# Second mixer's input units 0, 1 and 3 as split fp32r products in place of plain fp32 ones

**Profile.** One profiled execution on the slowest core, in us unless ns is written; L12 is line 12 of the kernel. 1 busy time (PEld: TensorE's weight loads), 2 busy tenths in 40 slices (PEclk: granted clock), 3 DMA queues, 4 the chain that ended last, 5 costly groups with the idle time before them and its releaser, 6 DMA issues. The chain is left out here.

```text
span 576.6 us, 5957 instructions; the slowest of 8 cores (574.4 to 576.6 us)
## 1 busy us (share of the span) xinstructions
PE 532.0 (92%) x2325; PEld 372.5 (65%) x2325; DVE 368.0 (64%) x417; ACT 293.8 (51%) x311; POOL 19.4 (3%) x45
## 2 busy tenths in 40 slices
PE   2999999999998997899999999999999979899872
PEld 2888888877886774488888877888885433333220
DVE  2698667663439788889898679999842852221103
ACT  3877454744247357187777559776722160231112
POOL 0000000000002000300000000000000001000000
PEclk9999999999998997999999999999999978999896
DMA  8999999664768674589999999999999999999991
GB/s 246 331 339 341 338 342 301 181 194 152 236 210 277 195 243 147 184 273 326 335 342 269 346 338 346 335 330 339 300 311 338 343 342 335 334 327 337 348 287 34
DMA packets 23675, 165.39 MB, mean 287 GB/s; under 512 B 2656, under 2 KB 2784, under 8 KB 4192
## 3 DMA queue, kind: packets, MB, share of 16 engines
q1 hardware_dynamic: 23488, 164.62, 87.2%
q10 hardware_dynamic: 160, 0.39, 0.2%
HBM read 164.74 MB, written 0.26 MB: 286 GB/s over the span
## 5 line engine op out<-in xcount | busy, mean ns | idle before, releaser
L787 DVE TENSOR_TENSOR w_low<-w_raw,w_hi 128x2048 fp32r<-128x2048 f32 (+1 forms) x108 | 236.0, 2228 | 54.2 <-ACT w_hi L506 54.1
L506 ACT CAST w_hi<-w_raw 128x2048 fp32r<-128x2048 f32 (+1 forms) x108 | 196.0, 1863 | 55.0 <-PE bank L1124 24.4
L1117 PE MATMUL bank<-w_hi,xh 128*128 128x512 f32 x256 | 101.6, 397 | 0.2 <-DVE w_low L787 0.2
L1119 PE MATMUL bank<-w_hi,xl 128*128 128x512 f32 x256 | 99.9, 390 | 0.0
L1118 PE MATMUL bank<-w_low,xh 128*128 128x512 f32 x256 | 99.8, 390 | 0.0
L1117 PEld LDWEIGHTS bank<-w_hi,xh 128*128 128x128 f32 x256 | 48.1, 188 | 10.7 <-DVE w_low L787 0.7
L1119 PEld LDWEIGHTS bank<-w_hi,xl 128*128 128x128 f32 x256 | 48.1, 188 | 10.3
L1118 PEld LDWEIGHTS bank<-w_low,xh 128*128 128x128 f32 x256 | 48.1, 188 | 9.5
L1117 PE MATMUL bank<-w_hi,acth 128*128 128x512 f32 x132 | 52.9, 401 | 1.1 <-DVE t_b L863 1.1
L1118 PE MATMUL bank<-w_low,acth 128*128 128x512 f32 x132 | 52.4, 397 | 0.0
L1119 PE MATMUL bank<-w_hi,actl 128*128 128x512 f32 x132 | 52.3, 396 | 0.0
(11 more groups left out here) (163 smaller groups left out, 516.0 us busy)
## 6 DMA issues: line engine op xcount, KB each, us to landing
w_raw<-in_stream SPq DMA_DIRECT2D x152, 1024.0 KB, 17.8
w_raw<-in_stream SPq DMA_DIRECT2D x8, 512.0 KB, 19.2
xa<-in_x_a SPq DMA_DIRECT2D x1, 512.0 KB, 5.1
xb<-in_x_b SPq DMA_DIRECT2D x1, 256.0 KB, 7.0
gfin<-in_g_final ACTq DMA_DIRECT2D x1, 256.0 KB, 9.4
out<-junk SPq DMA_DIRECT2D x1, 128.0 KB, 2.3
out<-junk ACTq DMA_DIRECT2D x1, 128.0 KB, 2.7
par<-in_par SPq DMA_DIRECT2D x1, 115.5 KB, 5.2
```

Source lines behind the costliest of these rows:

```text
L506: nc.scalar.copy(hi[:, i % HI_SLOTS, e], raw[n % RAW_SLOTS][:, e]).then_inc(hi_ready, 1)
L787: nc.vector.tensor_tensor(low[n % RAW_SLOTS][:, e], raw[n % RAW_SLOTS][:, e], hi[:, i % HI_SLOTS, e].bitcast(F32), ALU.subtract).then_inc( ...
L1117: nc.tensor.matmul(o, high, wh, start=first, stop=False)
L1119: return nc.tensor.matmul(o, lo, wh, start=False, stop=last)
```

**Starting point.**

- median of 3 runs: 580.05 us (579.63 to 599.38)
- profiled execution: its time, its span: 580.08 us, 576.6 us
- PE, DVE, ACT busy: 532.0, 368.0, 293.8 us
- weight stream, mean over the span: 287 GB/s
- mixer 1: its input units start, its last output unit ends: 436.10, 491.8 us
- mixer 1: VectorE's 60 convolution taps: 446.91 to 458.89 us
- mixer 1: scores read by VectorE: 465.48 us
- rounding of half a unit (ScalarE), its remainder (VectorE): 1863 ns, 2228 ns

**Computes.**

```python
for i in range(2):                                   # DEPTH
    h = rmsnorm(x, g_norm[i, 0])
    x = x + 0.5 * swiglu(h, w_ff_gate[i, 0], w_ff_up[i, 0], w_ff_down[i, 0])
    h = rmsnorm(x, g_norm[i, 1])
    u = h @ w_in[i]                                  # 1024 x 2048: the four input units
    y_attn = swa_sink_attention(q, k, v, sinks[i])   # slices of u; 8 heads, window 128
    z = u_ca * sigmoid(u_cg)
    y_conv = silu(layernorm(causal_dwconv(z, w_dw31[i]) + b_dw31[i]))
    y_sc = u_sb * causal_dwconv(u_sc * u_sx, w_sc3[i])
    y = concatenate([rms_normalize(y_attn), rms_normalize(y_conv), rms_normalize(y_sc)]) * g_grp[i]
    x = x + y @ w_out[i]
    h = rmsnorm(x, g_norm[i, 2])
    x = x + 0.5 * swiglu(h, w_ff_gate[i, 1], w_ff_up[i, 1], w_ff_down[i, 1])
return rmsnorm(x, g_final)
```

**Modification.** Three units move from direct to split.

```diff
-SPLIT_V = (0, 1, 2, 3)
+SPLIT_V = (0, 1, 2, 3, 4)
 ...
-DIRECT_IN = [(2,), (0, 1, 2, 3)]
+DIRECT_IN = [(2,), (2,)]
 DIRECT = ([UM[m] + i for m in range(2) for i in DIRECT_IN[m]] + [UM[m] + IN_UNITS + j for m in range(2) for j in range(2)]
 ...
```

**After the run.** Run time went up by 2.0%.

| | before | changed |
|---|---|---|
| median | 579.84 us (4 runs) | 596.33 us (4 runs, 591.48 to 604.92) |
| ratio | | 1.0197, 95% interval 1.0155 to 1.0238 |
| profiled execution: time, span of the slowest core | 580.08, 576.6 us | 591.48, 589.2 us |
| spans of cores 0 to 3 | 574.4, 575.5, 576.0, 576.3 us | 577.5, 579.4, 582.2, 579.2 us |
| spans of cores 4 to 7 | 576.0, 575.8, 576.6, 575.2 us | 588.8, 586.1, 589.2, 586.4 us |

The account below looks back on a forecast made before the run. The weight stream was taken to bound the end: a second mixer 3.5 to 7 us late, against 2 us of slack, idles the stream 2 to 5 us, all reaching the end: 580 + 3 = 583 us, range 579 to 588.

Parts of the forecast that it names:

- TensorE's saving buys nothing: Second mixer: split matmuls take 5.5 us a unit against 6.9; TensorE gains some 4 us over three units, none on the stream.
- the gate waits for unit 3: Second mixer: unit 3 lands at about 446 us, its rounding ends at 448, the gate comes at 451 instead of 444.3.
- the mixer ends 3.5 to 7 us late: Second mixer: scores come some 3.5 us later, and a probably halved clock adds another 3.3 us.
- half a clock: Second mixer: TensorE's wait of about 6 us probably halves its clock, as before the projection's 8 matmuls, adding 3.3 us.
- 2 us of slack are left: Second mixer's output slots: about 3.6 us of slack less about 2 us from issue to movement leaves the stream 2 us.
- the low clock is a matter of 3.3 us: Second mixer: the clock's cost is only the probable halving after TensorE's wait of about 6 us, 3.3 us.

**Why the prediction was wrong.**

**The main cause.** The changed kernel is slower (1.97% in the ratio, some 11 us) because its ScalarE and VectorE, in program order, must round and split the second mixer's input unit 3 before the convolution's sigmoid and gate, and that unit lands only at 443 to 449 us. The late gate holds up TensorE, the slots of the weight stream come back late, and the stream, which had run there with a share of 0.96 to 1.00, stands idle. On a chip where executions were found with all eight cores at a high clock (0.96 or more), the changed kernel took 592.3 us in its one such execution, beside 582.1 to 585.3 us in three of the kernel before. With the split products kept and only the sigmoid and gate put ahead of unit 3's rounding (the reordered kernel) it took 582.4 us, and with nothing split and only a wait added ahead of the sigmoid 591.1 and 594.2 us. So the late gate alone is worth some 7 to 10 us; the rest of the 11 us comes with a lower clock on some cores, of which the cause stays open.

**That TensorE's saving buys nothing: right.** It was predicted that a split unit takes 5.5 us (24 matmuls at 0.23 us) in place of 6.9 us, and that none of it reaches the end, since the stream is full. The 24 plain matmuls that stand in the prediction beside the 6.9 us are a slip: a plain unit has 16 records of 0.43 us. Unit 0 took 5.5 us on core 4 (436.9 to 442.4 us). The reordered kernel keeps all three savings and ends with the kernel before, its stream at a share of 0.99.

**That the gate waits for unit 3: right in kind, short in size.** Unit 3 was to land at 446 us by counting bytes back from the end, and the gate to come at 451 us. On the core that the prediction had looked at, the last half landed at 449.1 us and the gate ran at 453.5 us, 9.6 us later than before where 7 us were forecast. The count took the stream's mean rate over long stretches and had no allowance for it; on another core the rounding of that half began at 443.3 us, and the gate ran at 447.6 us. VectorE's remainder of that half, 2.3 us, was not in the sum; it ended at 453.35 us and the sigmoid at 452.8 us, so leaving it out cost 0.5 us. On a second chip the gate came 3.7 to 11.1 us later on four cores at a high clock than on the same cores with the gate put first.

**That the mixer ends 3.5 to 7 us late: the step that failed.** The scores were to come 3.5 us late, and half a clock in the projection to add 3.3 us. On cores 0 to 3, at a high clock, the scores were read 4.5, 6.6, 9.5 and 5.7 us later than before and the mixer's last addition began 3.8, 7.2, 9.2 and 6.2 us later. On cores 4 to 7 that addition began 9.4 to 13.9 us later. The half clock was met earlier than forecast, right behind the wait for the gate: the nine matmuls behind the transposes of z took 0.43 us each in place of 0.23 us, 1.8 us in all on core 6, more than the 1.4 us that a split unit saves. From a mixer that late the stream stood idle for 6.7 us on core 0 and 13.3 us on core 6 (there the low clock has a share in it), where 2 to 5 us were forecast, and the end moved by 7 to 10 us with every core at a high clock, where 3 us were forecast. This is a term of the right kind with too small a size, taken from one core while the time is that of the slowest of eight.

**That 2 us of slack are left: nearly right.** Cores 1, 2 and 3 ended 3.9, 6.2 and 2.9 us later with a mixer 7.2, 9.2 and 6.2 us late: 3.0 to 3.3 us were absorbed, and 0.7 us on core 0. The forecast of 3 us more for the whole time is what cores 0, 1 and 3 did (3.1, 3.9, 2.9 us), but the time is that of the slowest core.

**That the low clock is a matter of 3.3 us: failed too, on cores 4 to 7.** The forecast took only the half clock behind a pause, 8 matmuls in 6.63 us. On these cores the granted clock did come back to full after the late gate (8 matmul records in 3.43 us from 459.9 us on core 6), but between 462 and 465 us it fell to 0.81 on all four, and it was 0.81 from 490 us to TensorE's last matmul on core 6, neither of the two levels of 1.2 and 2.4 GHz but between them. From the scores to the mixer's last addition these cores took 27.8 to 29.0 us, cores 0 to 3 25.2 to 25.9 us. A unit of the last feed-forward took 4.20 us in place of 3.43 us. On core 6 TensorE then ran without a pause from 531 to 565 us, where it had idled 8.6 us for the stream, and these cores ended 10.3 to 12.8 us late. The Trainium skill, in "TensorE: Matmul & The Clock Gate", section "Seeing it yourself", knows such a third state: a peak-current limiter takes the clock to 13/16, 1.95 GHz. The 0.81 in this trace, and 3.43 / 4.20 = 0.82, agree with it.

**What stays open.** What brought the low clock to cores 4 to 7 in that execution isn't settled. Where the ratio was measured, three of the kernel before's four executions took 579.1 to 580.1 us, and each of the changed kernel's five had at least two cores at 0.941 or lower, which looks like a link. On the second chip there was none to see: cores at 0.938 or lower were in 4 of 7 executions of the kernel before and in 3 of 4 of the changed and of the reordered kernel. How the 11 us split on cores 4 to 7 is an estimate only: with 3 us of slack, scores 7.7 to 10.2 us late would by themselves have ended these cores some 5 to 7 us late, and the other 5 to 6 us would be the clock's.

**What to carry to other kernels.**

When an operation moves to an engine that runs in program order, look at what stands behind it in that engine's queue: here a prefetch-like rounding of the fourth unit stood ahead of the sigmoid of the first, harmless in the first mixer, where ScalarE rounded the unit without a wait and was ready for the sigmoid 2.5 us before TensorE was, and costly where the stream is only just ahead. A landing time counted back from a mean rate needs a margin of some 3 us, and for the slowest of 8 cores the late end of it counts. Where a stream bounds the end, a faster matmul is worth nothing, and a slot returned late costs all of its delay beyond the slack (0.7 to 3.3 us were absorbed on cores 0 to 3 here).

**What the runs showed of the hardware that was not expected.**

The granted clock of 0.81 can hold for 90 us, from 490 to 581 us on core 6 of the changed kernel, in a stretch in which TensorE is busy for 88.3 of 91 us. There all four cores of the die fell to it together, between 462 and 465 us. It need not be that of a whole die: in the reordered kernel on the second chip cores 0 and 1 had a mean of 0.978 beside 0.932 and 0.928 on cores 2 and 3, with granted clocks of 0.95 and 1.00 beside 0.81 and 0.81 from 200 to 220 us. The Trainium skill's page "TensorE: Matmul & The Clock Gate", in "Seeing it yourself", has the limiter take the whole die; here the pairs differed, and the measurement decides.

Under a low clock the stream itself kept its share when the gate was early: with units 0 and 1 alone split, six cores at 0.929 to 0.936 ended at 587.6 to 591.3 us and their stream's share from 464 to 531 us was 0.99 or 1.00. With the wait alone, cores at 0.921 to 0.934 ended at 592.2 to 599.6 us, with shares of 0.83 to 0.91. At a lower clock still an early gate did not save the stream: in the reordered kernel on the first chip cores 2 and 3, at 0.878 and 0.881, had shares of 0.74 and 0.72 and ended at 608.2 and 606.8 us.
